# Front of a recurrent mixer rearranged: other order of panels, row sums in strips, element-wise work moved to GpSimd

## The edit

- The recurrent gates (`rg_gates`), the forget panel `hf` and the gate panel come ahead of the five remaining convolution panels. `cp(768)` moves ahead of `spread`, the value panel `hv` ahead of `gd_x0`.
- Row lengths: `ones` has 32 columns instead of 128, and the eight sums go to strips of one bank (`aux`). ACT's logarithm and exponential then work on 128 x 512 instead of 128 x 2048. Eight matmuls with a constant selection matrix (`rn_spread`) put the results on all partitions of `acc`, and DVE multiplies from there.
- Panels `z0` and `hq` are evacuated by ACT together, in a step of their own (`later`).
- GpSimd computes the exponents' differences of HGRN (before: DVE), and the decay times beta (`dtb`), by which DVE multiplies the scores once; before, DVE multiplied by the decay and then by minus beta. ACT copies minus beta out of PSUM (before: DVE copied beta). Some memsets move from DVE to GpSimd, and `spread` is no longer in `AHEAD`.
- `rg_sweep` (the recurrence's scans) is a step of its own, ahead of `gd_scores`. Four sets of exponents instead of three are made in the front.
- Some semaphores are merged (`rg_w_loaded` into `cst_loaded`, `posc_loaded` into `pos_loaded`); these lines are left out below.

```diff
@@ -38,7 +38,7 @@
 DIL_HALF = DIL_D // 4 // 2
 RAW_SLOTS, SPLIT_SLOTS, OP_SLOTS = 3, 2, 4
 
-AHEAD = ("gate_log", "gd_ss", "spread")
+AHEAD = ("gate_log", "gd_ss")
 EARLY = 2
 
 
@@ -198,6 +198,7 @@
         A0 = 12 * T
         gd_in = view(A0, 12, T + 3)
         lt, sc = view(A0, 2, 4 * P), view(A0 + 1024, 2, 4 * P)
+        dtb = lt
         ltc, lto = view(A0 + 2048, 2, 4 * HP), view(A0 + 2560, 2, 4 * HP)
         vtok, ktok, go = lt, view(A0 + 2048, 4, P), view(A0 + 2048, 4, T)
         A1 = A0 + 12 * (T + 3)
@@ -223,6 +224,7 @@
         de = sq[:, :, :].rearrange("p (s a) t -> p s (a t)", s=4)
         hg_scores = [colb[:, 0, :], colb[:, 1, :], colb[:, 2, :], aux[:, :]]
         hrs = act_t[:, 0, :]
+        rn = hid[:, 1, :]
         gcol = small[:, 0:16]
         gexp = small[:, 16:20]
         dlast, bgexp = small[:, 136:140], small[:, 140:144]
@@ -486,34 +488,38 @@
             b = cp(RGX0, PC, "A", ("copy", rg_in[:, :, 3:], 0))
             e = gd_panel(0)
             step("rg_conv", l=l, evac=b)
+            f = cp(256, PC, "A", ("sigmoid", hf), split_first=True)
+            cp(GATES0, P, "A", ("copy", gt[0], 0, 8), by="dve")
+            step("gate_rows", l=l)
+            step("rg_gates", l=l)
             for i in range(1, 6):
-                n = gd_panel(i, split_first=i == 1)
-                if i == 1:
-                    cp(GATES0, P, "A", ("copy", gt[0], 0, 8), by="dve")
-                    step("gate_rows", l=l)
+                n = gd_panel(i)
                 step("gd_conv", l=l, i=i - 1, evac=e)
                 e = n
-            cp(2560, PC, "A", ("silu", z[:, 0:2, :]))
+            step("gd_strips", l=l)
+            z0 = panel(w[:, :, 2560:2560 + PC], KD, PC, "A", u_op, ready, by="act", evac=("silu", z[:, 0:2, :]), evac_later=True)
             step("gd_conv", l=l, i=5, evac=e)
+            step("hg_log", l=l, evac=f)
+            step("hg_cum", l=l)
             step("gate_log", l=l)
             step("gate_cum", l=l)
             step("gd_ss", l=l)
-            f = cp(256, PC, "A", ("sigmoid", hf))
-            step("rg_gates", l=l)
+            q = panel(w[:, :, 0:PC], KD, PC, "A", u_op, ready, by="act", evac=("silu", hq), evac_later=True)
+            for n in range(4):
+                step("hg_exponents", l=l, n=n)
+            step("rg_scan", l=l)
+            step("rn_spread", l=l)
             step("gate_copies", l=l)
-            e = cp(0, PC, "A", ("silu", hq))
-            step("hg_log", l=l, evac=f)
-            step("rg_scan", l=l)
+            step("later", panels=(z0, q))
+            step("hg_q", l=l, evac=q["n"])
+            cp(768, PC, "A", ("silu", hgate))
             step("spread", l=l)
-            step("hg_cum", l=l, evac=e)
-            for n in range(3):
-                step("hg_exponents", l=l, n=n)
             d = cp(RGX0 + PC, PC, "A", ("gelu", rgate))
+            step("rg_sweep", l=l)
             step("gd_scores", l=l)
-            cp(768, PC, "A", ("silu", hgate))
+            e = cp(512, PC, "B", ("copy", hv, 0), next_later=True)
             step("gd_x0", l=l)
             step("hg_first", l=l)
-            e = cp(512, PC, "B", ("copy", hv, 0), next_later=True)
             step("rg_end", l=l, evac=d)
 
             n = 0
@@ -525,8 +531,8 @@
                         n += 1
                     if half == 0:
                         step("gd_z", l=l, i=i)
-                    if n <= 9 and (half == 0 or i <= 3) and n + 2 < 8:
-                        step("hg_exponents", l=l, n=n + 2)
+                    if n <= 9 and (half == 0 or i <= 3) and n + 3 < 8:
+                        step("hg_exponents", l=l, n=n + 3)
                 if i == 1:
                     y_rg = operand(u32[:, 6:8, :].rearrange("p a b -> p (a b)"), [("rg_y", l + 1)])
                     step("op_hi", r=y_rg)
...
@@ -867,13 +876,46 @@
                 pool.wait_ge(sem("rg_root"), l + 1)
                 tt(rbx, rbx, rsq, ALU.mult).then_inc(sem("rg_ab"), 1)
 
+            def hg_exponents(r):
+
+                l, i = r["l"], r["n"]
+                n = ([P] + LEVELS)[i]
+                if i >= 4:
+                    pool.wait_ge(sem("pool_made"), 2 * l + 2)
+                    pool.wait_ge(sem("hg_scores"), 9 * l + i - 3)
+                else:
+                    pool.wait_ge(sem("hg_cum"), l + 1)
+                    pool.wait_ge(sem("gd_ss"), l + 1)
+                cv = by_block(hf, n)
+                dv = de[:, i % 4, :].rearrange("p (b two n) -> p b two n", two=2, n=n)
+                mid = bc(cv[:, :, 0, n - 1], 2, n)
+                tt(dv[:, :, 1, :], cv[:, :, 1, :], mid, ALU.subtract)
+                tt(dv[:, :, 0, :], mid, cv[:, :, 0, :], ALU.subtract).then_inc(sem("hg_de"), 1)
+
+            def spread(r):
+
+                pool.wait_ge(sem("rg_ab"), r["l"] + 1)
+                pool.wait_ge(sem("gates_read"), r["l"] + 1)
+                for j in range(NT):
+                    link(pool.memset(xt[halves[1], j, :].rearrange("p (h t) -> p h t", t=P)[:, :, 0:HP], 0.0))
+                for j in range(NT):
+                    ins = tt(dtb[:, j, :].rearrange("p (h t) -> p h t", t=P), dt_[:, j, :].rearrange("p (h t) -> p h t", t=P),
+                             rbeta[:, :, P * j:P * j + P], ALU.mult)
+                ins.then_inc(sem("pool_made"), 1)
+
+            def rg_end(r):
+                pool.wait_ge(sem("pool_made"), 2 * r["l"] + 1)
+                pool.wait_ge(sem("rg_y"), r["l"] + 1)
+                link(pool.memset(hat[halves[1], :, :, 0:HP], 0.0))
+                pool.memset(hatc, 0.0).then_inc(sem("pool_made"), 1)
+
...
@@ -1198,19 +1240,26 @@
                     last = mm(aux[:, 0:T], ones, sq[:, kk, :], kk == 0, kk == KD - 1)
                 last.then_inc(sem("norm_summed"), 1)
 
-            def gd_ss(r):
-                l = r["l"]
-                pe.wait_ge(sem("gd_sq"), 4 * l + 4)
-                for i in range(8):
-                    last = mm(acc[:, T * i:T * i + T], ones, sq[:, i, :])
+            def gd_strips(r):
+
+                pe.wait_ge(sem("gd_sq"), 4 * r["l"] + 4)
+                for i in (0, 2, 4, 6, 1, 3, 5, 7):
+                    last = mm(aux[32 * (i // 2):32 * (i // 2) + 32, T * (i % 2):T * (i % 2) + T], ones[:, 0:32], sq[:, i, :])
                 last.then_inc(sem("gd_ss"), 1)
+
+            def rn_spread(r):
+
+                pe.wait_ge(sem("gd_rn"), r["l"] + 1)
+                o = CONST_AT["sel"]
+                for i in (0, 2, 4, 6, 1, 3, 5, 7):
+                    g, s = slice(32 * (i // 2), 32 * (i // 2) + 8), 2 * (i // 2)
+                    last = mm(acc[:, T * i:T * i + T], cst[g, o + P * s:o + P * s + P], rn[g, T * (i % 2):T * (i % 2) + T])
+                last.then_inc(sem("rn_spread"), 1)
 
             def rg_gates(r):
                 l = r["l"]
-                pe.wait_ge(sem("gd_ss_read"), l + 1)
                 pe.wait_ge(sem("rg_xc"), 2 * (l + 1))
-                pe.wait_ge(sem("cst_loaded"), 16)
-                pe.wait_ge(sem("rg_w_loaded"), 16)
+                pe.wait_ge(sem("cst_loaded"), 32)
                 for g in range(2):
                     for t in range(2):
                         w = rg_w[:, (l * 4 + g * 2 + t) * P:(l * 4 + g * 2 + t + 1) * P]
@@ -1227,7 +1276,7 @@
 
                 l = r["l"]
                 pe.wait_ge(sem("gates_copied"), l + 1)
-                pe.wait_ge(sem("rg_gates_read"), l + 1)
+                pe.wait_ge(sem("gd_qk"), l + 1)
                 o = CONST_AT["sel"]
                 for i in (0, 2, 4, 6, 1, 3, 5, 7):
                     g = slice(32 * (i // 2), 32 * (i // 2) + 8)
...
@@ -1623,8 +1672,15 @@
                         act.activation(r["dst"][:, 2 * i:2 * i + 2, :].rearrange("p a b -> p (a b)"),
                                        colb[:, (r["c"] + i) % 3, :], ACT.Copy).then_inc(sem("act_evac"), 1)
                     return
-                if r["kind"] == "row" or r["by"] != "act":
+                if r["kind"] == "row" or r["by"] != "act" or r.get("evac_later"):
                     return
+                evacuate(r)
+
+            def later(r):
+                for p in r["panels"]:
+                    evacuate(p)
+
+            def evacuate(r):
                 if r.get("scaled"):
                     act.wait_ge(sem("scaled"), r["scaled"])
                 else:
@@ -1840,11 +1896,8 @@
                 link(act.activation(gt[5], gt[8], ACT.Ln))
                 act.activation(gt[6], gt[5], ACT.Exp, scale=-1.0).then_inc(sem("gates_e"), 1)
                 act.wait_ge(sem("gd_ss"), l + 1)
-                flat = sq[:, :, :].rearrange("p a b -> p (a b)")
-                act.activation(flat, acc[:, :], ACT.Ln, bias=bias_eps).then_inc(sem("gd_ss_read"), 1)
-                act.wait_ge(sem("gd_ss_read"), l + 1)
-                act.activation(flat[:, 0:1024], flat[:, 0:1024], ACT.Exp, scale=-0.5, bias=bias_lndk)
-                act.activation(flat[:, 1024:2048], flat[:, 1024:2048], ACT.Exp, scale=-0.5).then_inc(sem("gd_rn"), 1)
```

(105 more changed lines are left out.)

## The program it belongs to

```python
def l2norm(t):
    return t * lax.rsqrt(jnp.sum(t * t, axis=-1, keepdims=True) + EPS)

def hybrid_mixer(h, ...):
    proj = h @ w_in            # 256 x 1024 by 1024 x 3592 (hg 4x256, gd 4x512, b and a 4 each, rg 2x256)
    (hg_q, hg_f, hg_i, hg_g, gd_q, gd_k, gd_v, gd_z, gd_b, gd_a, rg_x, rg_gate) = jnp.split(proj, ...)
    # HGRN: 4 heads of 64
    q = silu(hg_q) * 64 ** -0.5
    f = lbf + (1.0 - lbf) * sigmoid(hg_f)
    o_hg = hgrn2_chunked(q, 1.0 - f, hg_i, log(f))     # decay exp(cum_t - cum_s) of every channel
    o_hg = head_rmsnorm(o_hg, hg_norm_w) * silu(hg_g)
    # gated delta rule: 4 heads of 128
    qkv = silu(causal_depthwise_conv(concat([gd_q, gd_k, gd_v]), gd_conv_w))
    cq = l2norm(cq) * 128 ** -0.5
    ck = l2norm(ck)
    beta = sigmoid(gd_b)
    g = -exp(gd_a_log) * softplus(gd_a + gd_dt_bias)
    o_gd = gated_delta_chunked(cq, ck, cv, g, beta)    # solves (1 + strict_lower(beta k k^T decay)) x = rhs
    o_gd = head_rmsnorm(o_gd, gd_norm_w) * silu(gd_z)
    # RG-LRU: 256 channels
    xc = causal_depthwise_conv(rg_x, rg_conv_w) + rg_conv_b
    o_rg = rg_lru(xc, ...) * gelu(rg_gate)             # r, i = sigmoid of block-diagonal products of xc
    return concat([o_hg, o_gd, o_rg]) @ w_out
```

## Baseline

| | |
|---|---|
| median of 2 runs | 1777.28 us (1776.83 to 1777.72) |
| profiled execution | 1777.0 us, span 1775.1 us |
| PE busy | 1731.2 us, 98% of the span |
| PEld busy | 1574.8 us, 89% |
| DVE busy | 1137.6 us, 64% |
| ACT busy | 970.0 us, 55% |
| POOL busy | 108.2 us, 6% |

### Profiler output for the unedited kernel

How to read it: one execution, slowest core, us unless ns; L and a number is a source line. 1 busy time by engine, 2 the same in 40 slices (tenths; PEclk the granted TensorE clock), 3 DMA queues, 4 the chain that set the end, 5 groups by cost and what they waited for, 6 DMA issues and landing times.

```text
span 1775.1 us, 30180 instructions
## 1 busy us (share of the span) xinstructions
PE 1731.2 (98%) x12974; PEld 1574.8 (89%) x12974; DVE 1137.6 (64%) x1348; ACT 970.0 (55%) x1113; POOL 108.2 (6%) x86
## 2 busy tenths in 40 slices
PE   9999999999999999999999999999999999999996
PEld 8888998898889888998898889989998889899996
DVE  6655788575657555698775556663465566765557
ACT  5544687564446444677564446644444464654445
POOL 1000001000000000001000000792000000000000
PEclk9999999999999999999999999999999999999998
DMA  8555562246555555563145566466255525555550
GB/s 279 167 189 181 164 190 73 73 158 198 190 187 170 190 190 191 162 191 103 58 143 191 189 195 203 157 207 204 73 177 180 166 73 167 166 172 187 189 180 33
DMA packets 206996, 290.80 MB, mean 164 GB/s; under 512 B 4656, under 2 KB 170672, under 8 KB 206736
## 3 DMA queue, kind: packets, MB, share of 16 engines
q1 hardware_dynamic: 206416, 287.11, 50.0%
q0 software_dynamic: 448, 1.77, 0.3%
HBM read 287.81 MB, written 1.05 MB: 163 GB/s over the span
## 4 chain that ended last, share of the span: by engine, by line
PE 82%; ACT 8%; DVE 6%; issue 2%; DMA 1%; SPq 0%; DVEq 0%; ACTq 0%
PE colb L929 54%; PE acc L929 27%; ACT w_hi L1551 3%; DVE u L2169 1%; DVE w_lo L2071 1%; DMA raw<-ffn_up 1%; PE acc L1129 0%; ACT L1673 0%; DVE x L2207 0%; DVE u L2206 0%; PE colb L1480 0%; DMA x<-x_t 0%; ACT arena L2020 0%; ACT op_hi L1696 0%; ACT L1661 0%
## 5 line engine op out<-in xcount | busy, mean ns | idle before, releaser
L2071 DVE TENSOR_TENSOR w_lo<-raw,w_hi 128x2048 fp32r<-128x2048 f32 x269 | 625.4, 2326 | 387.8 <-ACT w_hi L1551 387.2
L1551 ACT ACTIVATE w_hi<-raw 128x2048 fp32r<-128x2048 f32 x269 | 512.1, 1904 | 229.8 <-PE acc L929 182.2
L929 PE MATMUL colb<-u_both,w_hi 128*128 128x256 f32 (+1 forms) x3328 | 551.2, 321 | 0.8 <-ACT act_t L1643 0.2
L929 PEld LDWEIGHTS colb<-u_both,w_hi 128*128 128x128 f32 x3328 | 481.9, 190 | 48.9 <-ACT u_both L1791 2.8
L929 PE MATMUL colb<-u_both,w_lo 128*128 128x256 f32 x2240 | 291.3, 283 | 0.3 <-DVE w_lo L2071 0.3
L929 PEld LDWEIGHTS colb<-u_both,w_lo 128*128 128x128 f32 x2240 | 283.2, 191 | 6.1 <-DVE w_lo L2071 0.5
L929 PE MATMUL colb<-w_hi,u_both 128*128 128x512 f32 (+1 forms) x480 | 109.9, 377 | 0.0
L929 PEld LDWEIGHTS colb<-w_hi,u_both 128*128 128x128 f32 x480 | 85.2, 188 | 16.3 <-issue 0.3
L929 PE MATMUL acc<-w_lo,op_hi 128*128 128x512 f32 x384 | 96.5, 394 | 3.2 <-DVE w_lo L2071 3.2
L929 PE MATMUL acc<-op_hi,w_hi 128*128 128x256 f32 x544 | 96.9, 286 | 0.9 <-ACT arena L1929 0.9
L929 PE MATMUL acc<-w_hi,op_hi 128*128 128x512 f32 x384 | 96.3, 392 | 0.4 <-ACT w_hi L1551 0.4
(11 more groups left out here) (334 smaller groups left out, 1835.9 us busy)
## 6 DMA issues: line engine op xcount, KB each, us to landing
raw<-w_in SPq DMA_DIRECT2D x78, 1024.0 KB, 5.2
raw<-ffn_up SPq DMA_DIRECT2D x44, 1024.0 KB, 5.3
raw<-ffn_down SPq DMA_DIRECT2D x44, 1024.0 KB, 4.8
raw<-ffn_gate SPq DMA_DIRECT2D x43, 1024.0 KB, 5.3
raw<-w_up SPq DMA_DIRECT2D x16, 1024.0 KB, 5.4
raw<-w_down SPq DMA_DIRECT2D x16, 1024.0 KB, 4.8
raw<-w_out SPq DMA_DIRECT2D x8, 1024.0 KB, 4.9
raw<-w_ret_out SPq DMA_DIRECT2D x8, 1024.0 KB, 4.8
```

What stands on the lines that cost most here:

```text
L929: return pe.matmul(o, a, b, start=start, stop=stop, skip_group_check=True)
L1551: act.activation(split_view(w_hi, r), raw[:, p % RAW_SLOTS, 0:r["kt"] * r["nc"]], ACT.Copy)\
L2071: tt(split_view(w_lo, r), raw[:, p % RAW_SLOTS, 0:r["kt"] * r["nc"]], split_view(w_hi, r).bitcast(F32), ALU.subtract).then_inc(sem("w_lo_r ...
```

## Expected

TensorE, busy 98% of the span, was taken to bound the kernel. Per layer 1.3 + 3.1 + 1.5 + 1.5 - 1.5 = about 5.9 us, 12 us in two layers: 1765 us, range 1755 to 1778 us.

## On the chip

| | before | after |
|---|---|---|
| median | 1776.84 us (1775.62 to 1778.49, 9 runs) | 1782.23 us (1780.24 to 1784.69, 10 runs) |
| span of the profiled execution | 1775.1 us | 1780.2 us |
| PE busy | 1731.2 us | 1730.3 us |
| DVE, ACT, POOL busy | 1137.6, 970.0, 108.2 us | 1124.8, 964.7, 146.9 us |

What follows compares the result with a forecast made beforehand.

Steps and rivals of the forecast that it cites:

- The wait of 3.10 us ahead of the scores goes, and its slow clock with it: In each layer's front, TensorE's wait before the score matmuls goes, 3.1 us, and the slow clock behind it, about 1.5 us.
- The length sums fall from 3.61 to about 2.3 us: Key and query lengths in the front: 32-column strips and a spreading back replace full-width matmuls, 1.3 us won per layer.
- Value panel and first solve product change places: 1.5 us given back: Behind the first solve product no panel covers its evacuation any more, a loss of about 1.5 us per layer.
- 1.5 us per layer from the solve: In the solve, five exponents per layer go from DVE to GpSimd; 1.5 of 5.7 us counted as on the path.
- The early exponents on GpSimd hold ACT; I expect most of that to be hidden: In the front, four early exponents on GpSimd, about 1.3 us each, hold ACT, which also splits weights; mostly hidden.
- The strongest way to the other side: ACT waits for GpSimd's exponents, the next split behind; TensorE starves 5 us, clock drops; near 1785 us, no own chance.

## Review

### Why the prediction was wrong

The prediction was 1765 us, 0.7% faster; the kernel takes 1782.2 us, 0.3% slower, outside the range of 1755 to 1778 us.

**The main cause.** The change put a new hole of 6.4 us, with 3.0 us of half clock in and behind it, into TensorE's stream of each layer, where the old hole was 3.1 us with 1.7 us behind it. The hole has two parts: 3.3 us in which TensorE waits for the lengths' roots of ACT, and 3.2 us in which it waits for the gate rows of DVE.

- The roots. Before, ACT made them and DVE alone read them, at 264.5 us; the first matmuls that use DVE's product began at 282.0 us. Now TensorE itself spreads them, one panel (5.8 us) after the end of the z panel, for which ACT's weight split ahead of the roots waits, and they are ready 9.1 us after it. HGRN's logarithm and a table load, 1.9 us, come ahead of them on ACT.
- The gate rows. Between the end of the z panel and the gate copies TensorE now has one panel and the spreading of the roots, about 6.9 us of work (a panel 5.8, the spreading 1.1). Before, it had the length sums, a panel and the recurrent gates, 10.85 us by its timeline (254.38 to 265.23 us). The gate rows are now ready 14.3 us behind that point (262.7 to 277.0 us), where they were ready after 9.9 us (254.4 to 264.3 us). HGRN's bounds, a wait of 2.2 us for ACT's logarithm and a scan come ahead of them on DVE, and GpSimd's exponent differences, at the same time, stretch the gates' DVE chain from 3.8 to 6.3 us.

ACT also takes four exponentials, waiting for the differences, ahead of the recurrent gates' roots, the gate copies, the late evacuation and the next weight split. Neither of the two waits ends with this work, but it comes due right behind them, so that it takes up the gain when the gate rows come sooner.

**What shows it.** With the four early sets of differences not computed, nothing else changed, the kernel took 1776.7 us, level with the one before, and the front grew by 1.1 us in the first layer and not by 4.2. What hangs on these sets is thus as large as the whole measured difference (a run with less work than the kernel before, which made three of these sets on DVE). The 3.26 us for the roots and the slow clock stayed in it, so that it was level, and not 12 us faster as I had forecast for the change. With the sets back on DVE and ACT's exponentials left in place, the gate rows came 2.5 us sooner and the time stayed at 1782.3 us; ACT now waited 3.46 us for the differences, which ended 1 us later than GpSimd's had. With ACT's four exponentials moved behind those of the decays (and DVE's differences behind one clamp), all work done, it took 1778.6 us. So, once GpSimd no longer slows DVE, some 3 to 3.7 of the 5.4 us go to the place of the sets in ACT's order. The ratios to before are 1.0012 (1.0002 to 1.0021) for this kernel and 1.0029 (1.0018 to 1.0039) with ACT's order left. ACT's exponentials moved while GpSimd keeps the sets was not tried, so that the two causes are not told apart in the changed kernel itself.

With one of ACT's table loads ahead of the roots taken out, the wait for them fell by 1.4 us, the wait for the gate rows grew by 2.35 us, and the time stayed at 1782.3 us. The order of HGRN's logarithm was tested too. Put behind the gates, with the sets on DVE, it cut the two waits to 1.3 us each, but the kernel took 1785.3 and, with the sets one panel further back, 1784.1 us, as the same work then held the value panel's weights or DVE's work on the scores. An order of all this work that also fills the rest of the hole was not found, and whether there is one stays open.

**Point by point, by the first layer.**

- "The wait of 3.10 us ahead of the scores goes, and its slow clock with it": this happened at the scores, which start without a wait and take 3.73 us instead of 5.47. The step failed in what it left out: I followed the chain from the spread to the scores only, and not the ones from the z panel's end to the spreading of the roots and to the gate copies, from which 4.0 us of cover had been taken. I also called ACT nearly full there; in the trace before it was busy 3.91 of 5 us from 275 to 280 us and 1.70 of 5 us from 280 to 285 us. It was full ahead of that, at 4.91 to 4.96 of 5 us in each window of 5 us from 255 to 275 us. As a net term it was not -4.6 us but +3.3 us of waits (3.26 + 3.17 - 3.10) and +1.3 us of clock (3.01 - 1.74).
- "The length sums fall from 3.61 to about 2.3 us": right in the size of the matmuls, strips 1.07 and spreading 1.15 us at full clock, 1.39 us won. But the price of having the roots come back through TensorE, the wait of 3.26 us for them, was in no term.
- "Value panel and first solve product change places: 1.5 us given back": the right mechanism, 0.96 us measured. From the first solve product to HGRN's first level it took 8.10 us less the panel's 5.95 before, and 3.11 us after.
- These add up to 3.33 + 1.27 - 1.39 + 0.96 = 4.2 us, the 4.24 us by which the front grew.
- "1.5 us per layer from the solve", where five sets go to GpSimd: 0.45 us in the first layer and 1.76 us in the second. The mean, 1.1 us, is near, but the layers differ by a factor of four, and no run tried the later sets alone, so it isn't shown that they are what paid. The price behind it was read too high: 0.73 us for DVE's first subtraction is a mean of 1.36, 0.41 and 0.41 us. In the solve it takes 0.42 us, and five sets are 4.2 us, not 5.7. The one of 1.36 us ran beside a GpSimd product of 1.27 us, so the trace before held a sign of what was overlooked:

```profile
283.21 1.36 DVE L2448 TENSOR_TENSOR sq<-arena 128x256 f32<-128x256 f32 x1
...
284.82 0.41 DVE L2448 TENSOR_TENSOR sq<-arena 128x256 f32<-128x256 f32 x1
```

- "The early exponents on GpSimd hold ACT; I expect most of that to be hidden": this failed. I priced them in GpSimd's time alone, and neither as slower DVE instructions nor as a wait in the middle of ACT's order. I put their cost at about nothing; without them the kernel was 5.5 us faster, 2.8 us per layer.
- The strongest way to the other side, ACT held by GpSimd's exponents with evacuations and splits behind it, was to add 10 us per layer and end near 1785 us. The kernel took 8.6 us per layer more than forecast, so the size was near, but in part by luck: TensorE waited for the roots, which ACT makes ahead of the exponentials, and for the gate rows of DVE, and not for a split.

The Trainium skill, in "SBUF — State Buffer", section "Who interferes with whom", says that a DVE instruction with two inputs in SBUF contends with a GpSimd one that reads SBUF, and that the ports they share are an exclusive lock. The traces agree: GpSimd's first subtraction took 2.58 us and ended 0.5 us after DVE's split of 2.27 us beside it, and DVE's 8x256 operations took 0.72 to 0.83 us beside GpSimd and 0.41 us without it. The same page, in "Summary: rules for kernel authors", advises for the two engines: "Schedule whichever is off the critical path". Here DVE's gate chain, on which TensorE's second wait ends, was the one slowed; and with the differences on DVE instead, ACT's wait behind them took up the gain.

### What to carry to other kernels

When matmuls are removed or moved ahead, list for each later matmul what it waits for, and count the cover left between the start of that chain and the matmul; a chain that had only 1 us less than its cover (9.9 of 10.85 us) becomes the hole. A result that another engine now sends back through TensorE is a new wait as well. An element-wise operation moved to an idle engine is priced three times: its own time, the other engine's instructions beside it, and every instruction that stands, in program order, behind the engine that waits for its result. A wait removed at one matmul is a gain only when the same work doesn't come due at another.

### What was not expected of the hardware

- Two waits of TensorE of 1.3 us, with 1.15 us of short matmuls between them, were enough for the half clock: the following 32 matmuls took 6.57 us instead of 4.09, at a granted clock of 0.59 over 275 to 280 us. One wait of 3.10 us ahead of the scores had cost 1.74 us before the change. Here the shorter waits were thus not cheaper: with the copies between them at half clock too, they cost 3.0 us of clock.
- DVE and GpSimd beside each other cost both: a GpSimd product of 128x512 took 1.29 us alone and 3.75 us where DVE ran short subtractions one after the other, and two of them 4.58 us beside a split and a scan of DVE's, which themselves took 2.47 and 2.35 us instead of 2.29 and 1.27.
- Two table loads of ACT for the same functions, one behind the other, cost 1.28 us each; taking one out won nothing here (1782.3 us with and without it), as DVE's rows ended last.
